# Own-token, branch and output products as split f32r products with the tokens stationary, and the residual path by rows

## What was changed

- Every own projection, branch gate, branch product and `w_out` product is now `rows_unit`: one 256-column chunk, split into f32r parts, 24 products with the 80 tokens stationary. A chunk's first half of `w_hi` is released after half of its products. Only projections whose result is needed by channel are turned.
- Branch gates and merges stay by row (token on the partition). The gate's bias is added by two products with a row selector. Merges of the first two branches are fillers, put between the steps of the mLSTM scan.
- The parts of the mixers' outputs are made by `y_split`; the merged rows are turned once and split (`Halved`).
- `w_out`, the residual and both norms after it work by row: squares summed by ScalarE's accumulator, the gain rows turned ahead, the norm of `mix` applied after the product. The residual's input is loaded by row and `y` is stored by row in two halves.
- mLSTM state updates go one per gate/up unit into the FFN stage, and all their stores behind it. A gate/up unit is turned after the next unit's products.

Left out of the diff: where buffers lie, how the host lays out the inputs, and the biases' split.

```diff
@@ -203,7 +203,7 @@
         n = len(self.chunks)
         self.chunks.append(what)
-        if what[0] == "small" or what[0] == "w_in" and what[1] in SPLIT_AT:
+        if what[0] not in ("ada", "ffn", "down"):
             self.split_no[n] = len(self.split_no)
             self.split_chunks.append(n)
         return n
...
+        def emptied(self, act, half):
+            if half == 0 and self.old in c.half_read:
+                act.wait_ge(*c.half_read[self.old])
+            else:
+                act.wait_ge(c.full, c.last_unit[self.old])
...
         def act(self, act):
             c.landed(act, self.n)
             if self.no >= c.SPLIT:
-                act.wait_ge(c.full, c.last_unit[c.split_chunks[self.no - c.SPLIT]])
-            for _, w in self.halves:
+                self.old = c.split_chunks[self.no - c.SPLIT]
+            for i, w in self.halves:
+                if self.no >= c.SPLIT:
+                    self.emptied(act, i)
                 act.activation(c.hi[:, self.no % c.SPLIT, w], c.whole(self.n)[:, w], ACT.Copy).then_inc(c.hi_done, 1)
...
+    class Turned(Slot):
+        def __init__(self, n, engine, take, engine_waits=()):
+            super().__init__()
+            self.unit = None
+            self.product = rows_unit(n, h_parts_of, "act", lambda act, acc: act.activation(self.rows, acc, ACT.Copy), H, (self.room,))
             settle()
-            pending.append(lambda: self.turn(blocks_n, engine, take, engine_waits))
-        def room(self, eng):
-            if self.old is not None:
-                self.old.filled(eng)
-        def turn(self, blocks_n, engine, take, engine_waits):
+            pending.append(lambda: self.turn(engine, take, engine_waits))
...
-    def own_unit(ns, engine, take, flat, waits=(), engine_waits=()):
-        return Turned(ns, lambda k: flat[:, k * OWN:(k + 1) * OWN], PW // P, engine, take, waits, engine_waits)
+    h_parts_of = lambda i, k: h[:, k, i, 0:OWN]
+    y_parts_of = lambda i, k: y_parts[:, k, i, :]
+    def rows_unit(n, lhs, engine, take, waits=(), engine_waits=(), bias=None, cls=None):
+        unit = (cls or Weighted)(c, n, None, engine, None, waits, engine_waits)
+        unit.gradual, no = True, c.split_no[n]
+        c.half_chunks += 1
+        c.half_read[n] = (S("w_half_read"), c.half_chunks)
+        acc = unit.bank[0:OWN, 0:CW]
+        def products(pe):
+            for i in range(2 if bias is not None else 0):
+                pe.matmul(acc, sel[:, bias:bias + 1].to_broadcast([P, OWN]), bias_parts[:, i, :], start=(i == 0), stop=False)
+            for k in range(KT):
+                if k == KT // 2:
+                    pe.wait_ge(c.lo_done, 2 * no + 2)
+                pe.matmul(acc, lhs(0, k), c.part(c.hi, n, k, slice(0, CW)), start=(k == 0 and bias is None), stop=False)
+                pe.matmul(acc, lhs(0, k), c.part(c.lo, n, k, slice(0, CW)), start=False, stop=False)
+                last = pe.matmul(acc, lhs(1, k), c.part(c.hi, n, k, slice(0, CW)), start=False, stop=(k == KT - 1))
+                if k == KT // 2 - 1:
+                    last.then_inc(S("w_half_read"), 1)
+            return last
+        unit.products = products
+        unit.take = lambda eng: take(eng, acc)
+        add(unit)
+        return unit
...
-        return lambda: own_unit([stream("own", "w_in", c0, half) for half in range(2)], "act", take, h_flat, (on(c, "h_own"),),
-                                [w for w in engine_waits])
-    half_b = sb("half_b", [P, 4 * KT])
-    add(Do(dve=lambda dve: dve.tensor_scalar(half_b[:], col("b_gates"), 0.5, None, ALU.mult).then_inc(S("half_b"), 1)))
+        return lambda: Turned(stream("w_in", c0), "act", take, engine_waits)
...
+    class Gate(Slot):
+        def __init__(self, i, q):
+            super().__init__()
+            self.merge = None
+            self.unit = branch_gate(i, q, self.rows, (self.room,))
+            settle()
...
+    def branch_gate(i, q, rows, engine_waits):
+        return rows_unit(stream("w_in", C_BR + i * D + q * CW), h_parts_of, "act",
+                         lambda act, acc: act.activation(rows, acc, ACT.Tanh, scale=0.5), BIAS, engine_waits, i * KT // 2 + q)
+    merge_us = []
+    def merge(i, q, g, gate_taken):
+        dst = merged[:, q * CW:(q + 1) * CW]
+        def take(dve, acc):
+            if i == 0:
+                return dve.scalar_tensor_tensor(dst, g, 1.0, acc, ALU.add, ALU.mult)
+            dve.scalar_tensor_tensor(g, g, 1.0, acc, ALU.add, ALU.mult)
+            dve.drain()
+            return dve.tensor_tensor(dst, dst, g, ALU.add)
+        made = rows_unit(stream(("w_br_ssd", "w_br_gla", "w_br_ml")[i], q * CW), y_parts_of, "dve", take, (on(c, "y_split", i + 1),),
+                         (gate_taken,))
+        merge_us.append(made)
+        return made
...
+    def gated_merge(i, q):
+        def both():
+            gate = Gate(i, q)
+            gate.merge = merge(i, q, gate.rows, gate.unit.taken)
+            return gate.merge
+        return both
...
+    def last_gate(q):
+        return lambda: branch_gate(2, q, br_last[:, q * CW:(q + 1) * CW], [lambda eng: [u.filled(eng) for u in ML_US[-1]]])
...
+    def y_split(flat, ready):
+        before = merge_us[-4:]
+        i = len(merge_us) // 4
+        src = blocks(flat)
+        def act(act):
+            ready(act)
+            for u in before:
+                u.filled(act)
+            act.activation(y_parts[:, :, 0, :], src, ACT.Copy).then_inc(S("y_hi"), 1)
+        def dve(dve):
+            dve.wait_ge(S("y_hi"), i + 1)
+            dve.tensor_tensor(y_parts[:, :, 1, :], src, y_parts[:, :, 0, :].bitcast(F32), ALU.subtract).then_inc(S("y_split"), 1)
+        add(Do(act=act, dve=dve))
...
-    fillers = [(name, u) for name, us in (("z", zs), ("gq", gqs), ("gr", grs), ("mq", mqs), ("mo", mos), ("br", brs))
-               for u in us]
-    credit = [0]
+    fillers = [(name, u) for name, us in (("z", zs), ("gq", gqs), ("gr", grs), ("mq", mqs), ("mo", mos)) for u in us]
+    later_fillers = [[("m%d" % i, gated_merge(i, q)) for q in range(4)] for i in range(2)] + [[("g2", last_gate(q)) for q in range(4)]]
     def fill(k):
-        credit[0] += k
-        while credit[0] >= 2 and fillers:
-            credit[0] -= 2
+        for _ in range(min(k, len(fillers))):
             name, u = fillers.pop(0)
             keep.setdefault(name, []).append(u())
...
+    y_split(z_flat, on(c, "ya"))
+    for items in (later_fillers[0], [("split", lambda: y_split(yb_flat, on(c, "yb")))], later_fillers[1], later_fillers[2]):
+        fillers.extend(items)
...
-        fill(2)
-        steps(3)
-    merged = blocks(gvo_all)
-    m_tmp = x_cm[:].rearrange("p (r b) t -> p r b t", r=2)
-    merge_us = []
-    for i, (name, flat, w) in enumerate((("ya", z_flat, "w_br_ssd"), ("yb", yb_flat, "w_br_gla"), ("yc", mq_flat, "w_br_ml"))):
-        for q in range(2):
-            blk = slice(4 * q, 4 * q + 4)
-            g = br[:, i * KT + 4 * q:i * KT + 4 * q + 4, :]
-            def take(dve, acc, g=g, blk=blk, i=i, q=q):
-                if i == 0:
-                    return dve.scalar_tensor_tensor(merged[:, blk, :], g, 1.0, acc, ALU.add, ALU.mult)
-                t = m_tmp[:, q % 2]
-                dve.scalar_tensor_tensor(t, g, 1.0, acc, ALU.add, ALU.mult)
-                dve.drain()
-                last = dve.tensor_tensor(merged[:, blk, :], merged[:, blk, :], t, ALU.add)
-                if i == 2:
-                    dve.drain()
-                    last = dve.tensor_scalar(merged[:, blk, :], merged[:, blk, :], 0.5, None, ALU.mult)
-                return last
-            merge_us.append(own_unit([stream("own", w, q * PW, half) for half in range(2)], "dve", take, flat, (on(c, name),),
-                                     (keep["br"][2 * i + q].taken,)))
+        fill(1)
...
+    y_split(mq_flat, on(c, "yc"))
...
+    for q in range(4):
+        merge(2, q, br_last[:, q * CW:(q + 1) * CW], keep["g2"][q].taken)
+        if q == 1:
+            g_mix_us = gain_rows(0, g_mix)
+        if q == 2:
+            g_ffn_us = gain_rows(1, g_ffn)
...
+    class Halved(Make):
+        readers = 2
+        def act(self, act):
+            self.filled(act)
+            act.activation(y_parts[:, self.ks, 0, :], self.acc, ACT.Copy, scale=0.5).then_inc(self.free, 1)
+        def dve(self, dve):
+            dve.wait_ge(self.free, self.before + 1)
+            dve.scalar_tensor_tensor(y_parts[:, self.ks, 1, :], self.acc, 0.5, y_parts[:, self.ks, 0, :].bitcast(F32),
+                                     ALU.mult, ALU.subtract).then_inc(self.free, 1)
...
+    class Out(Weighted):
+        readers = 2
+        def act(self, act):
+            self.filled(act)
+            act.activation(sq_rows[:, self.at], self.acc, ACT.Square, accum_out=ssq[:, self.q:self.q + 1]).then_inc(self.free, 1)
+        def dve(self, dve):
+            dve.wait_ge(self.free, self.before + 1)
```

(168 more changed lines are left out.)

143 lines of the change are left out of this document (81 added, 62 removed).

## What the kernel has to compute

```python
def _mixers(h, st, p):
    (z, xbc, dt_raw, gq, gk, gv, gr, glr, mq, mk, mv, mi, mf, mo, br) = jnp.split(h @ p['w_in'], idx, axis=-1)
    ...   # SSD scan -> y_a (gate z), GLA scan -> y_b (gate gr), mLSTM scan -> y_c (gate mo), each group-normed
    g = jax.nn.sigmoid(br + p['b_branch']).reshape(bsz, length, 3, D_MODEL)
    merged = (g[:, :, 0] * (y_a @ p['w_br_ssd']) + g[:, :, 1] * (y_b @ p['w_br_gla'])
              + g[:, :, 2] * (y_c @ p['w_br_ml']))
    return merged @ p['w_out'], states

def _layer(x, c, st, p):
    sh1, sc1, g1, sh2, sc2, g2 = split(silu(c) @ p['w_ada'] + p['b_ada'], 6)
    h = _rmsnorm(x, p['g_pre_mix']) * (1.0 + sc1) + sh1
    mix, st_new = _mixers(h, st, p)
    x = x + g1 * _rmsnorm(mix, p['g_post_mix'])
    h = _rmsnorm(x, p['g_pre_ffn']) * (1.0 + sc2) + sh2
    f = (jax.nn.silu(h @ p['w_ffn_gate']) * (h @ p['w_ffn_up'])) @ p['w_ffn_down']
    x = x + g2 * _rmsnorm(f, p['g_post_ffn'])
    return x, st_new
```

## Where the time went without the edit

| | |
|---|---|
| median of 3 runs | 777.29 us (773.23 to 779.59) |
| the profiled execution | 781.22 us, its slowest core's span 779.7 us |
| spans of the 8 cores | 760.9 to 779.7 us |
| mean granted TensorE clock | 0.905 to 0.872 |
| PE busy | 682.9 us (88%) |
| VectorE / ScalarE / GpSimd busy | 267.2 / 148.6 / 42.6 us |
| HBM read | 137.30 MB, 182 GB/s over the span |
| chain that ended last | PE 76%, DMA 9%, VectorE 5%, issue 3%, ScalarE 3% |

### Its profile

How to read it: one execution, slowest core, us unless ns; L and a number is a source line. 1 busy time by engine, 2 the same in 40 slices (tenths; PEclk the granted TensorE clock), 3 DMA queues, 4 the chain that set the end, 5 groups by cost and what they waited for, 6 DMA issues and landing times.

```text
span 779.7 us, 17805 instructions; the slowest of 8 cores (760.9 to 779.7 us)
## 1 busy us (share of the span) xinstructions
PE 682.9 (88%) x7052; PEld 602.9 (77%) x7052; DVE 267.2 (34%) x631; ACT 148.6 (19%) x309; POOL 42.6 (5%) x60
## 2 busy tenths in 40 slices
PE   0659859989999799999999999999899889988795
PEld 0348647878979777889998898999788778877695
DVE  2253654455563344334033424131322232111001
ACT  2041443222050112222121022011010011111000
POOL 0310020000150200000001000000000000000000
PEclk9859659988999989999889899988888777889887
DMA  8972324543593324335221717153669753999791
GB/s 251 338 265 96 110 76 140 164 162 138 189 309 125 129 88 164 129 148 213 108 109 32 256 55 271 55 182 145 217 204 301 254 216 112 311 315 308 256 335 60
DMA packets 22261, 143.01 MB, mean 183 GB/s; under 512 B 3989, under 2 KB 4373, under 8 KB 5542
## 3 DMA queue, kind: packets, MB, share of 16 engines
q1 hardware_dynamic: 22182, 141.88, 53.7%
HBM read 137.30 MB, written 4.57 MB: 182 GB/s over the span
## 4 chain that ended last, share of the span: by engine, by line
PE 76%; DMA 9%; DVE 5%; issue 3%; ACT 3%; DVEq 1%; POOL 0%; ACTq 0%; SPq 0%; POOLq 0%
PE bank L363 16%; PE bank L629 10%; PE bank L630 10%; PE bank L631 10%; DMA w_raw<-in_weights 9%; PE bank L360 9%; PE bank L543 6%; PE bank L710 3%; PE bank L2086 1%; PE bank L596 1%; PE bank L2052 1%; DVE w_lo L533 1%; DVE mid L969 1%; PE bank L2099 1%; DVE mid L966 1%
## 5 line engine op out<-in xcount | busy, mean ns | idle before, releaser
L629 PE MATMUL bank<-w_hi,acts 128*128 128x256 f32 x448 | 135.3, 302 | 1.7 <-DVE w_lo L533 1.7
L630 PE MATMUL bank<-w_lo,acts 128*128 128x256 f32 x448 | 128.5, 287 | 0.0
L631 PE MATMUL bank<-w_hi,acts 128*128 128x256 f32 x448 | 128.5, 287 | 0.0
L629 PEld LDWEIGHTS bank<-w_hi,acts 128*128 128x128 f32 x448 | 87.5, 195 | 7.7 <-issue 7.2
L360 PE MATMUL bank<-w_raw,gvo 128*32 128x384 f32 (+1 forms) x624 | 82.2, 554 | 10.9 <-DMA w_raw<-in_weights 8.3
L363 PE MATMUL bank<-w_raw,h_own 128*32 128x128 f32 x720 | 90.0, 290 | 0.0
L360 PE MATMUL bank<-w_raw,h_own 128*32 128x384 f32 (+1 forms) x720 | 89.2, 529 | 0.0
L630 PEld LDWEIGHTS bank<-w_lo,acts 128*128 128x128 f32 x448 | 87.3, 195 | 1.8 <-issue 1.4
L631 PEld LDWEIGHTS bank<-w_hi,acts 128*128 128x128 f32 x448 | 87.3, 195 | 0.0
L363 PEld LDWEIGHTS bank<-w_raw,h_own 128*32 128x32 f32 x720 | 79.8, 113 | 4.9
L363 PE MATMUL bank<-w_raw,gvo 128*32 128x128 f32 (+1 forms) x624 | 82.6, 300 | 0.0
(11 more groups left out here) (384 smaller groups left out, 1066.0 us busy)
## 6 DMA issues: line engine op xcount, KB each, us to landing
w_raw<-in_weights SPq DMA_DIRECT2D x122, 1024.0 KB, 7.0
front<-in_x SPq DMA_DIRECT2D x2, 1024.0 KB, 9.6
states<-in_s_ssd SPq DMA_DIRECT2D x1, 1024.0 KB, 10.0
gla_s<-in_s_gla SPq DMA_DIRECT2D x1, 1024.0 KB, 12.9
ml_s<-in_s_mlc SPq DMA_DIRECT2D x1, 1024.0 KB, 14.8
out_ssd<-states SPq DMA_DIRECT2D x1, 1024.0 KB, 10.1
states<-in_s_mlc SPq DMA_DIRECT2D x1, 1024.0 KB, 8.3
out_gla<-gla_s SPq DMA_DIRECT2D x1, 1024.0 KB
```

Of the source, the lines that this page charges most:

```text
L629: pe.matmul(out, lhs(0, k), rhs(0, k), start=(k == 0), stop=False)
L630: pe.matmul(out, lhs(0, k), rhs(1, k), start=False, stop=False)
L631: last = pe.matmul(out, lhs(1, k), rhs(0, k), start=False, stop=(k == steps - 1))
```

## Expected

Bound: TensorE with DMA about as tight in the streaming stage, TensorE alone mid-kernel. Savings of 12, 4, 9, 4, 2 and 3 us made 34, less 10 for splits: 777.3 - 24, about 753 us, range 737 to 773.

## Timing with the edit

Change in run time: +1.9%.

The kernel takes 792.62 us (median; the lowest run 791.22) against 777.87 us before: a ratio of 1.0193, 95% interval 1.0135 to 1.0252, slower by 14.8 us. One of the four runs took 848.86 us, with the cores of one die at a granted clock of 0.79 to 0.80, and the ratio leaves it out. The profiled execution took 791.22 us, its slowest core's span 789.7 us, against 781.22 and 779.7 before.

What follows compares the result with a forecast made beforehand.

Steps and rivals of the forecast that it cites:

- the charge for the splits: 46 more chunks to split, 2.0 us of ScalarE and 2.4 of VectorE each, mostly hidden behind products: 10 us charged.
- the other side: Each of 46 splits holds TensorE or a scan's chain 1.2 us: 55 us, about 798 us; slower by over 1%: 0.07.
- the rate: Own-token products, 512 columns at full clock: 6.3 us packed becomes 5.7 us split; about 12 us saved over 23 units.
- The gain of 34 us before the charge: Whole kernel: the sum of all predicted savings, 34 us, before 10 us were charged for the splits.
- The tail: Last w_out turn to first gate/up product: 17 us becomes about 8, state updates moving out; 9 us saved.
- the last norm and store: End of the kernel: the last norm and store shorten by 4 us.
- The gap between the last merge product and w_out: Between merges and w_out: the gap shortens by 2 us.
- The state updates: Two updates of 3.5 us leave the tail; gate/up's waits for weights (13.3 us for one) can hold the updates.
- Early merges: Eight 1 MB loads go into the slack middle; last streaming stage then load-limited at 3.4 us a chunk: 3 us saved.

## Review

### Why the prediction was wrong

Main cause, shown: the fillers that kept TensorE busy while VectorE and ScalarE worked on the convolution now need these two engines themselves. Before, an own projection needed only its weights. Now it waits for a split whose halves stand, in order, behind the convolution's taps on VectorE and its silu on ScalarE. The stage up to the own tokens' SSD sums (the first stage) went from 223.4 to 251.9 us, and TensorE's waits in it for the splits of own chunks are 40.1 us in all; where the kernel before waited for parts or for VectorE there, it was 16.0 us. With the first eight own units as plain f32 products again the stage took 221.4 us and the median core's span fell from 784.5 to 756.0 us (the kernel 773.8 us). With no split of any own, gate, branch or w_out chunk the stage took 221.5 us and the kernel 751.8 us.

- **The step that failed** was the charge for the splits: "Most hides behind products; I charge 10 us". All 46 of them together cost 41 us (792.6 against 751.8, on different chips; 42.7 us by the median core's span). In the first stage it is 30.4 us, in the stretches from there to the first gate/up product 20.9 us (406.2 against 385.3 without splits); a slower gate/up stage at a lower granted clock in the run without splits, 7 us, stands against it. The prediction took the splits as work that runs beside the products, and named no wait that shows it; VectorE and ScalarE were 34% and 19% busy before, which doesn't tell. 17.9 of the 30.4 us stay when the work is taken away and only the order is kept, with the two slots of parts shared (239.4 us for the stage against 221.5 without the wait); the work itself makes 12.5.
- The prediction named the other side: half of each split's 2.4 us on the path, and 798 us. The kernel came out at 792.6. It gave this too small a chance. That the numbers lie so near is partly luck, as a loss of 55 us was set against a gain of 34, where the runs have 41 against 26. The trace of before held a hint: TensorE's longest waits between 80 and 270 us, 13.3 us, were for the parts of convolution chunks, and 46 more chunks would be put through the same two queues.
- **The second step that failed: the rate.** 512 columns for the own tokens were said to take 5.7 us "at full clock" as split products against 6.3 us as plain f32 ones, 12 us less over 23 units (0.6 us each would even be 13.8). The 6.3 us are not of the full clock: in the kernel before a unit took 5.2 us where the granted clock was 1.00 (133.0 us) and 6.3 us where it was 0.81 (580.1 us). Split, two chunks take 5.6 us at 1.00 (2.8 each). At the full clock the new form is thus 0.4 us dearer. The products of the 23 units took TensorE 134 us before, those of the 46 chunks 151 us after (medians of the eight cores, waits left out); 9 to 11 of the chunks ran at a mean granted clock under 0.70, most of them behind a wait. A gain there was only where units had run at 0.81 and chunks now ran at 1.00, as in the last streaming stage.
- The Trainium skill, "TensorE: Matmul & The Clock Gate", section "Wait — 56ns, not 53.3ns?", gives N divided by the clock and about 2.5 ns on top at the full clock. By that a product on 256 columns is estimated at 109 ns, and at 213 ns at the lower clock. This trace has 0.12 us at the full clock, so the measurement decides, and 0.21 to 0.22 us at 0.50, where the estimate agrees.
- The gain of 34 us before the charge was thus too high: without splits the kernel is 26 us below the one before. Most of that lies from the SSD sums to the first gate/up product (385.3 us against 418.8), where the state updates moved out too.
- **The tail** held in kind: from the last w_out product to the first gate/up product 18.2 us became 10.6 us (17 and 8 were said), and the last norm and store took 7.9 us instead of 11.0 (a gain of 3.1, 4 was said). The gap between the last merge product and w_out did not shrink: 4.3 us before, 4.4 after, since turning and splitting the merged rows took the place of the copies.
- **The state updates** were said to vanish in the gate/up stage's waits for weights, "13.3 us for one". They did not: with the updates left out that stage takes 73.1 us instead of 78.2, so 5.1 of their 12.7 us are paid. The 13.3 us were a load's time in the chain, most of it beside running products. TensorE itself waited for weights only 8.3 us in the whole stage, as its waits from 650 to 734 us of the kernel before show (us in total, times, longest), and 12.7 us don't fit in there:

```profile
PE bank L360 <- DMA w_raw<-in_weights: 8.3, 7, 3.7
```

  Moreover the down stage grew from 34.2 to 39.3 us. A wait for weights came up there, as TensorE's waits from 650 us of the kernel after show:

```profile
PE bank L2410 <- ACT z_then_merged L2400: 7.3, 1, 7.3
PE bank L360 <- DMA w_raw<-in_weights: 4.0, 1, 4.0
PE bank L2448 <- DVEq L2442: 1.9, 1, 1.9
```

  All four stores of the mLSTM states, 2 MB, are issued from 740.0 us on, ahead of the down stage's last eight loads. That they are what delays these loads is inferred from the order and the size; it was not tried. The 7.3 us are the two norms by rows, with TensorE idle.
- **Early merges** were said to relieve the last streaming stage. From the SSD sums to the first gate/up product the kernel did gain 12.6 us (418.8 to 406.2), but this holds the state updates' move too, and the splits of the gates and branches took 20.9 us of what there was.

Left open: whether both fillers' splits ahead of the taps would bring the 17.9 us back. It needs a third slot of parts (16 KB of each partition) and was not tried. With only one split moved ahead the stage gained 2.1 us, since the copy of the first filler's rows then waited behind the silu (13.4 us in three waits) and the second filler's split stayed where it was.

### What to carry to other kernels

Filler work is worth what it does not need: before a filler is made cheaper on TensorE, look which engines have to act before it can start, and what stands in front of them in those engines' queues at the place where the filler is meant to cover. The busy share of these engines doesn't tell it. Here TensorE waited 3.9 to 7.2 us in each of the convolution's four iterations. In the stages without such a chain its waits for a split were 0.4 to 3.6 us each, and together with the move of the state updates these stages still gained 12.6 us.

A product's cost is worth comparing only with the granted clock of its stretch beside it. The plain f32 unit of 6.3 us was one at 0.81; at 1.00 it took 5.2 us, less than the 5.6 us of the form that was to save time.

### What the hardware showed that was not expected

- A hole of 6 to 7 us in TensorE's work costs more than itself: the granted clock falls inside it (0.68 in the mean from 197 to 203 us), and the next 24 products take 5.4 us at 0.50 instead of 3.0 us at 1.00. Over the five waits that was 10.5 us on top of 40.1. Not all of it is added by the change: the kernel before ran at 0.50 to 0.57 for 5 us behind its waits at 91, 110 and 165 us too.
- The stretch from the mLSTM denominators to the first gate/up product had a granted clock of 0.79 to 0.84 on the eight cores of the kernel before, where column-group f32 products stood end to end, and 0.87 to 0.94 after, with f32r products. Whether the form of the products or their density makes the difference was not tried.
